# A one-core hybrid layer: the router's table of rows is summed on TensorE instead of scattered to memory

## The chip, the core and the metric

The kernel runs on one NeuronCore of a Trainium2 chip. A core has five engines with an instruction stream each (TensorE for matmuls, VectorE, ScalarE, GpSimd and SyncE, which here only issues DMAs), an on-chip memory of 128 partitions, eight banks that matmuls write to (PSUM), and 16 DMA engines. The metric is the device time of one execution in microseconds (us), the median of the runs.

## The reference

One layer: a mixer of sparse attention and mLSTM, cross attention into 256 memory tokens, then a hierarchical mixture of experts, and a last norm. The change is in the mixture of experts, of which this is the part that matters (512 tokens, D = 2048, 4 groups of 8 experts, hidden width 512):

```python
g_sel = jnp.argmax(g_logits, axis=-1)
e_logits = take_along_axis(e_logits, g_sel)                  # the 8 of the chosen group
top_p, top_local = lax.top_k(jax.nn.softmax(e_logits), 2)
gates = p_g * top_p / top_p.sum(-1, keepdims=True)
expert_id = g_sel[:, None] * 8 + top_local                   # 1024 pairs (token, expert)
row_tok = full(n_rows, N).at[row].set(stok)                  # pairs sorted into blocks by expert
row_w = zeros(n_rows).at[row].set(sw)
def expert_block(tok, e):
    xb = x_pad[tok]
    return (silu(xb @ w_gate[e]) * (xb @ w_up[e])) @ w_down[e]
y = segment_sum(y_rows * row_w, row_tok)
```

## The kernel before, in words

All stages up to the router stream their weights through a ring of four buffers and multiply them as sums of a high and a low part. The change touches the place where the router ends and the loop over experts begins.

Pairs are sorted into blocks of 64 slots. Block b belongs to expert b; 15 further blocks stand ready for experts with more than 64 pairs, so there are NB = 47 blocks. The table `slots` [128, 47, 4] holds for each slot (partition) and block (column) the token to gather, the row of `y_rows` to scatter to, and the gate. It is held twice, in partitions 0 to 63 and 64 to 127. A slot that no pair fills holds an index beyond the bounds of the gather and the scatter, which leave out such rows.

The router. TensorE makes the logits (`route`, L1007) and turns them (L1021). VectorE finds the two experts of each token, makes `one_hot` and `chose` (L1954), TensorE sums `chose` over the tokens ahead (L1027, L1030) into `rank` and `count`, and VectorE works out block and slot of each pair (L1958 to L1984). It writes a record (token, row, gate, 0) for each pair into `slot_new` and its place into `row_i` (L1987). GpSimd scatters these records into `slot_rows` in HBM with eight indirect DMAs (L634), over a table of empty slots that SyncE had stored there earlier (L480), and SyncE reads the table back twice (L533, semaphore `slot_land`).

The experts. For block b GpSimd copies a column of `slots` into `take_idx` (L647) and gathers 64 rows of `h_rows` into `xg` (L649). TensorE turns `xg` (L1037), ScalarE and VectorE write its high and low part (`rows_out`, L1450 and L1999), and TensorE multiplies by gate and up weights (L1052, L1053), then down. The result is scattered into `y_rows` (L661).

The weights of an expert come in 12 pieces of 1 MB: pieces 0 to 3 of gate, 4 to 7 of up, 8 to 11 of down. They land in `e_raw0` to `e_raw6`. ScalarE writes a rounded copy (`e_hi`, L1430), VectorE the rest (`e_lo`, L1916, called the subtraction below). Pieces 0 to 4 of expert 0 use `e_raw0` to `e_raw4`, pieces 5 to 7 use `e_raw0` to `e_raw2` again. SyncE issues a piece into a buffer only when VectorE has done the subtraction from it, and it issues in one fixed order, written out in the program: pieces 5, 6, 7 of expert 0, the two read-backs of the table, piece 9, then the pieces of expert 1, whose first goes into `e_raw0` and waits for the subtraction of piece 5. The order on every engine is the order of the code.

Of the kernel before, what the change touches and what calls it, by code (L numbers as in the profile page):

```python
# [18 lines left out]
F32 = mybir.dt.float32  # L19
F32R = mybir.dt.float32r  # L20
I32 = mybir.dt.int32
# [5 lines left out]
P = 128  # L27
# [21 lines left out]
OUT_OF_RANGE = 1 << 20  # L49
# [14 lines left out]
def layer(nc, x, mem, norm_mix_g, w_in, kv_norm_g, k_idx_norm_g, w_uk, w_uv, conv_w, conv_b, gate_b,  # L64
          ml_norm_g, w_out, norm_x_g, mem_norm_g, w_cq, w_ckv, w_co, norm_ffn_g, w_group, b_group,
          w_router, b_router, w_gate, w_up, w_down, final_norm_g, out):
    with ExitStack() as ctx:
# [87 lines left out]
        def small(name, shape, dt=F32):  # L155
# [33 lines left out]
        slot_none = small("slot_none", [2 * NB, BLOCK // 2 * 4], I32)  # L189
        slot_new = small("slot_new", [P, TT, 2, 4], I32)  # L190
# [8 lines left out]
        iota_b = small("iota_b", [1, MAX_MORE])  # L199
        r_bias = small("r_bias", [P, G + NE])  # L200
# [40 lines left out]
        row_i = small("row_i", [P, TT, 2], I32)  # L241
# [3 lines left out]

        h_rows = nc.dram_tensor("h_rows", (T, D), F32, kind="Internal").ap()
        y_rows = nc.dram_tensor("y_rows", (2 * T, D), F32, kind="Internal").ap()
        slot_rows = nc.dram_tensor("slot_rows", (NB * BLOCK, 4), I32, kind="Internal").ap()
# [42 lines left out]
        r_land, r_done, r_out, r_back, r_chose, r_neg, r_exp, r_rank, r_row, none_land, slot_store, slot_land = (  # L291
            sem(s) for s in ("r_land", "r_done", "r_out", "r_back", "r_chose", "r_neg", "r_exp", "r_rank",
                             "r_row", "none_land", "slot_store", "slot_land"))
# [112 lines left out]
        def _(sp):  # L406
# [72 lines left out]
            sp.wait_ge(route_consts, 1)  # L479
            sp.dma_start(slot_rows.rearrange("(p n) c -> p (n c)", p=2 * NB), slot_none[:, :]).then_inc(none_land, 16)  # L480
# [97 lines left out]
        def _(pool):  # L578
# [19 lines left out]
            pool.memset(slot_none[:, :], OUT_OF_RANGE).then_inc(route_consts, 1)  # L598
# [5 lines left out]
            pool.memset(slot_new[:, :, :, :], 0).then_inc(pool_own, 1)  # L604
# [7 lines left out]
            pool.iota(tok_f[:, :, :, 0], [[P, TT], [0, 2]], base=0, channel_multiplier=1,  # L612
                      allow_small_or_imprecise_dtypes=True).then_inc(pool_own, 1)
            pool.iota(tok_f[:, :, :, 1], [[P, TT], [T, 2]], base=0, channel_multiplier=1,
# [28 lines left out]
            def take(b):  # L643

                if not (isinstance(b, int) and b == 0):
                    pool.wait_ge(xg_turned, b)
                pool.tensor_copy(take_idx[:, :], slots[0:BLOCK, col(b), :].rearrange("s b c -> s (b c)")).then_inc(take_copied, 1)  # L647
                wait_alone(pool, take_copied, b + 1, slot_land, 32)
                pool.indirect_dma_start(  # L649
                    out=xg[:, :], out_offset=None, in_=h_rows[:, :],  # L650
                    in_offset=bass.IndirectOffsetOnAxis(ap=take_idx[:, 0:1], axis=0),
                    bounds_check=T - 1, oob_is_err=False).then_inc(xg_land, 16)

            def put(b):

                if not (isinstance(b, int) and b == 0):
                    wait_alone(pool, y_store, b * 16, slot_land, 32)
                pool.tensor_copy(put_idx[:, :], slots[0:BLOCK, col(b), :].rearrange("s b c -> s (b c)")).then_inc(put_copied, 1)
                pool.wait_ge(put_copied, b + 1)
                wait_alone(pool, y_out, b * 4 + 4, slot_land, 32)  # L660
# [31 lines left out]
        def _(pe):  # L692
# [320 lines left out]
            pe.wait_ge(route_consts, 2)  # L1013
# [17 lines left out]
            ins.then_inc(r_rank, 1)  # L1031

# [23 lines left out]
            def folded(b, u, out_, sem_):  # L1056

                wait_alone(pe, out_, b + 1, route_consts, 2)
# [61 lines left out]
        def _(act):  # L1120
# [291 lines left out]
            def e_split(b, r, more=False):  # L1412
# [3 lines left out]
                if first_ and r == 3:  # L1416
                    act.wait_ge(slot_land, 32)
# [25 lines left out]
            for r in range(3):  # L1443
                e_split(0, r)

# [76 lines left out]
        def _(dve):  # L1522
# [397 lines left out]
            dve.wait_ge(route_consts, 2)  # L1920
# [34 lines left out]
            for r in range(3):  # L1955
                e_split(0, r)
# [37 lines left out]
            dve.tensor_copy(more_i[:, :], more_f[:, :]).then_inc(more_done, 1)  # L1994

# [51 lines left out]
            dve.wait_ge(slot_land, 32)  # L2047
# [79 lines left out]
```

## Time and profile before

| | before |
|---|---|
| median of 3 runs | 2610.08 us (2609.06 to 2612.74) |
| the profiled execution, its own time | 2609.71 us |
| span from its first to its last instruction | 2607.9 us |
| TensorE busy | 2373.8 us, 91% |
| VectorE busy | 1530.6 us, 59% |
| ScalarE busy | 1214.9 us, 47% |
| GpSimd busy | 305.7 us, 12% |
| DMA, mean over the span | 223 GB/s |

The two halves differ. The dense stages up to some 1414 us are TensorE's; the expert loop runs from some 1500 to 2545 us, and there the DMA queue is full. The shares of the whole span mix both. What happens between them, where the router's table is made, is a stretch of some 50 us in which single waits can be followed.

### The profile page before, as it was taken

To read this page: it belongs to the slowest core of one execution; us is meant where nothing else is said; L and a number is where in the kernel's file an instruction comes from. 1 tells how busy PE (TensorE), PEld (TensorE's weight loads), DVE (VectorE), ACT (ScalarE), POOL (GpSimd) and SP (SyncE) were. 2 spreads that over 40 slices of the span, in tenths; PEclk is the share of its full clock that TensorE was granted. 3 is DMA by queue.
4 is the path that set the end of the run, shared out by engine and by line. 5 is a ranking of instruction groups with operands and counts; after the bars stand their busy time and mean duration, and the time that the engine had idled before them with its cause. 6 is when DMAs were issued, how large, how long until landed. Compare 5 with 4: busy or idle time off the path is not lost.

```text
span 2607.9 us, 31347 instructions
## 1 busy us (share of the span) xinstructions
PE 2373.8 (91%) x11141; PEld 1866.7 (72%) x11141; DVE 1530.6 (59%) x1704; ACT 1214.9 (47%) x1376; POOL 305.7 (12%) x182
## 2 busy tenths in 40 slices
PE   6999999989999999999998299999999999999990
PEld 6888588667889998885887276666666666666660
DVE  4322376564335543223223488888888888888875
ACT  4222333354323442223222266776776777776751
POOL 0000000000000000000000112222222222222222
PEclk9999999999999999999999699999999999999995
DMA  4333133202424653320433489999999999999985
GB/s 174 97 96 97 48 92 95 71 25 91 147 93 147 177 181 126 97 89 1 120 96 118 144 309 400 410 402 394 410 395 394 413 404 395 407 398 400 402 331 215
DMA packets 141965, 580.45 MB, mean 223 GB/s; under 512 B 24395, under 2 KB 26705, under 8 KB 86737
## 3 DMA queue, kind: packets, MB, share of 16 engines
q1 hardware_dynamic: 136528, 562.85, 57.9%
q0 software_dynamic: 5376, 16.81, 2.0%
q8 instruction: 36, 0.59, 0.1%
q14 instruction: 25, 0.20, 0.0%
HBM read 571.15 MB, written 25.23 MB: 229 GB/s over the span
## 4 chain that ended last, share of the span: by engine, by line
PE 61%; DMA 17%; DVE 12%; issue 5%; ACT 4%; POOL 0%; DVEq 0%; SPq 0%; ACTq 0%; POOLq 0%
PE psd L726 42%; DMA e_raw<-in_w_gate_dram 8%; DMA e_raw<-in_w_down_dram 7%; DVE e_lo L1916 5%; PE psx L1052 3%; PE psx L1053 3%; PE psd L1080 2%; ACT e_hi L1430 2%; DVE y_sb L2025 1%; PE psd L987 1%; PE psx L1037 1%; PE psx L968 1%; PE psx L762 1%; PE psx L1060 1%; ACT y_sb L1474 1%
## 5 line engine op out<-in xcount | busy, mean ns | idle before, releaser
L1916 DVE TENSOR_TENSOR e_lo<-e_raw,e_hi 128x2048 fp32r<-128x2048 f32 x320 | 721.2, 2286 | 138.3 <-ACT e_hi L1430 136.0
L1535 DVE TENSOR_TENSOR w_lo<-w_raw,w_hi 128x1024 fp32r<-128x1024 f32 (+1 forms) x240 | 291.0, 1213 | 642.4 <-ACT w_hi L1130 642.3
L1430 ACT ACTIVATE e_hi<-e_raw 128x2048 fp32r<-128x2048 f32 x320 | 602.1, 1912 | 88.3 <-DMA e_raw<-in_w_gate_dram 65.3
L1130 ACT ACTIVATE w_hi<-w_raw 128x1024 fp32r<-128x1024 f32 (+1 forms) x240 | 252.0, 1050 | 763.9 <-PE psd L726 763.9
L1052 PE MATMUL psx<-e_hi,xt_pair 128*128 128x512 f32 x1024 | 430.1, 420 | 67.1 <-DVE e_lo L1916 61.5
L1053 PE MATMUL psx<-e_lo,xt_pair 128*128 128x512 f32 x1024 | 418.2, 408 | 0.0
L726 PE MATMUL psd<-w_hi,act_hi 128*128 128x512 f32 (+1 forms) x832 | 320.7, 385 | 6.1 <-DVE act_lo L1591 2.0
L726 PE MATMUL psd<-w_hi,act_lo 128*128 128x512 f32 (+1 forms) x832 | 319.7, 384 | 0.0
L726 PE MATMUL psd<-w_lo,act_hi 128*128 128x512 f32 (+1 forms) x832 | 319.6, 384 | 0.0
L1052 PEld LDWEIGHTS psx<-e_hi,xt_pair 128*128 128x128 f32 x1024 | 204.1, 199 | 138.9 <-DVE e_lo L1916 90.8
L661 POOL DMA_INDIRECT y_rows<-y_sb,put_idx x32 | 208.6, 6517 | 588.8 <-DVE y_sb L2025 588.8
L1080 PE MATMUL psd<-e_raw,he 128*128 128x512 f32 x512 | 231.7, 595 | 3.4 <-DVE y_sb L2025 3.4
L1053 PEld LDWEIGHTS psx<-e_lo,xt_pair 128*128 128x128 f32 x1024 | 204.1, 199 | 41.7
L726 PE MATMUL psd<-act_hi,w_hi 128*128 128x512 f32 x576 | 224.2, 389 | 0.0
L726 PE MATMUL psd<-act_lo,w_hi 128*128 128x512 f32 x576 | 224.1, 389 | 0.0
L726 PE MATMUL psd<-act_hi,w_lo 128*128 128x512 f32 x576 | 224.1, 389 | 0.0
L726 PEld LDWEIGHTS psd<-w_hi,act_hi 128*128 128x128 f32 x832 | 156.8, 189 | 37.9 <-issue 2.9
L726 PEld LDWEIGHTS psd<-w_lo,act_hi 128*128 128x128 f32 x832 | 156.9, 189 | 29.8
L726 PEld LDWEIGHTS psd<-w_hi,act_lo 128*128 128x128 f32 x832 | 156.7, 188 | 30.0
L1080 PEld LDWEIGHTS psd<-e_raw,he 128*128 128x128 f32 x512 | 94.6, 190 | 98.6 <-issue 96.2
L726 PEld LDWEIGHTS psd<-act_hi,w_lo 128*128 128x128 f32 x576 | 108.1, 188 | 22.6
L726 PEld LDWEIGHTS psd<-act_hi,w_hi 128*128 128x128 f32 x576 | 108.1, 188 | 22.6 <-DVE w_lo L1535 0.4
(305 smaller groups left out, 2932.5 us busy)
## 6 DMA issues: line engine op xcount, KB each, us to landing
e_raw<-in_w_gate_dram SPq DMA_DIRECT2D x128, 1024.0 KB, 11.3
e_raw<-in_w_up_dram SPq DMA_DIRECT2D x128, 1024.0 KB, 7.9
e_raw<-in_w_down_dram SPq DMA_DIRECT2D x128, 1024.0 KB, 10.0
w_raw<-in_w_in_dram SPq DMA_DIRECT2D x72, 512.0 KB, 3.6
w_raw<-in_w_ckv_dram SPq DMA_DIRECT2D x64, 512.0 KB, 3.7
w_raw<-in_w_out_dram SPq DMA_DIRECT2D x32, 512.0 KB, 3.6
w_raw<-in_w_cq_dram SPq DMA_DIRECT2D x32, 512.0 KB, 3.6
w_raw<-in_w_co_dram SPq DMA_DIRECT2D x32, 512.0 KB, 3.6
```

The lines of the kernel that those rows point to most:

```text
L661: pool.indirect_dma_start(out=y_rows[:, :], out_offset=bass.IndirectOffsetOnAxis(ap=put_idx[:, 1:2], axis=0), in_=y_sb[:, :], in_offset=No ...
L726: ins = pe.matmul(o, a, c, start=(kt == 0 and q == 0), stop=(kt == KT - 1 and q == 2))
L762: ins = pe.transpose(psx[g][:, P * k:P * k + P], src[t % 2][:, kt * P:kt * P + P], ident[:, :])
L968: ins = pe.matmul(psx[n % 3][:, 0:N_MEM], x_q[:, 4 * h + d, P * i:P * i + P], x_k[:, 4 * h + d, :], start=(d == 0), stop=(d == 3))
L987: ins = pe.matmul(psd[d][:, :], x_v[:, m, c:c + P], xp_t[:, h % 2, m, :], start=(m == 0), stop=(m == MT - 1))
L1052: pe.matmul(psx[u][:, :], pair, e_hi[SLOT[r]][:, c], start=(q == 0 and k == 0), stop=False)
L1053: ins = pe.matmul(psx[u][:, :], pair, e_lo[SLOT[r]][:, c], start=False, stop=(q == 3 and k == 3))
L1080: ins = pe.matmul(psd[m][:, :], he[:, f, :], raw_at(b, r)[:, c], start=(f == 0), stop=False)
L1130: act.activation(w_hi[j % 2][:, :, 0:w], w_raw[j % 4][:, :, 0:w], ACT.Copy).then_inc(hi_done, 1)
L1430: act.activation(e_hi[n][:, :], raw_at(b, r)[:, :], ACT.Copy).then_inc(e_hi_done, 1)
L1535: dve.tensor_tensor(w_lo[j % 2][:, :, 0:w], w_raw[j % 4][:, :, 0:w], w_hi[j % 2][:, :, 0:w].bitcast(F32), ALU.subtract).then_inc(lo_done, 1)
L1916: dve.tensor_tensor(e_lo[n][:, :], raw_at(b, r)[:, :], e_hi[n][:, :].bitcast(F32), ALU.subtract).then_inc(e_lo_done, 1)
```

## The change

The table `slots` is no longer built in HBM. VectorE makes for each of the 8 groups of 128 pairs a 0/1 table of the slot (`slot_of`, 64 columns) and one of the block (`block_of`, 47 columns), and multiplies the latter by the token, the row and the gate (`slot_val`, 47 x 3 columns). TensorE sums slot_of^T x slot_val over the groups, once into bank 0 and once into bank 1. VectorE copies bank 0 into the lower half of `slots`, ScalarE bank 1 into the upper half. Token and row are kept as the number minus 2048, and 2048 is added at the copy, so that a slot without a pair holds 2048. The scatters, the store of empty slots, the read-backs and SyncE's waits for them are gone. Two of the three early subtractions (pieces 1 and 2 of expert 0) stand later: one ahead of the copy of bank 0, one behind it.

```diff
-OUT_OF_RANGE = 1 << 20
+OUT_OF_RANGE = 4 * T
@@ SyncE
-            sp.wait_ge(route_consts, 1)
-            sp.dma_start(slot_rows.rearrange("(p n) c -> p (n c)", p=2 * NB), slot_none[:, :]).then_inc(none_land, 16)
...
-            sp.wait_ge(slot_store, 16 * 2 * TT)
-            for k in range(2):
-                sp.dma_start(slots[BLOCK * k:BLOCK * k + BLOCK, :, :],
-                             slot_rows.rearrange("(b s) c -> s b c", s=BLOCK)).then_inc(slot_land, 16)
@@ GpSimd
-            pool.wait_ge(none_land, 16)
-            pool.wait_ge(r_row, 1)
-            for t in range(TT):
-                for k in range(2):
-                    pool.indirect_dma_start(
-                        out=slot_rows[:, :], out_offset=bass.IndirectOffsetOnAxis(ap=row_i[:, t, k:k + 1], axis=0),
-                        in_=slot_new[:, t, k, :], in_offset=None,
-                        bounds_check=NB * BLOCK - 1, oob_is_err=False).then_inc(slot_store, 16)
-            pool.wait_ge(slot_land, 32)
+            pool.wait_ge(slot_made, 2)
...
-                pool.tensor_copy(take_idx[:, :], slots[0:BLOCK, col(b), :].rearrange("s b c -> s (b c)")).then_inc(take_copied, 1)
+                pool.tensor_copy(take_idx[:, 0:2], slots[0:BLOCK, col(b), 0:2].rearrange("s b c -> s (b c)")).then_inc(take_copied, 1)
@@ TensorE, behind the matmuls of rank and count
+            pe.wait_ge(r_row, 1)
+            for bank in (0, 1):
+                for n in range(2 * TT):
+                    ins = pe.matmul(psx[bank][0:BLOCK, 0:3 * NB], slot_of[:, n, :],
+                                    slot_val[:, n, :, :].rearrange("p b c -> p (b c)"),
+                                    start=(n == 0), stop=(n == 2 * TT - 1))
+                ins.then_inc(slot_summed, 1)
@@ ScalarE, behind e_split(0, 0) to e_split(0, 2)
+            act.wait_ge(slot_summed, 2)
+            got = psx[1][0:BLOCK, 0:3 * NB].rearrange("s (b c) -> s b c", c=3)
+            act.activation(slots[BLOCK:P, :, 0:2], got[:, :, 0:2], ACT.Copy, bias=float(OUT_OF_RANGE)).then_inc(slot_high, 1)
+            act.activation(slots[BLOCK:P, :, 2].bitcast(F32), got[:, :, 2], ACT.Copy).then_inc(slot_high, 1)
@@ VectorE
-            for r in range(3):
-                e_split(0, r)
+            e_split(0, 0)
             dve.wait_ge(r_rank, 1)
...
-            link(dve.tensor_tensor(row_f[:, :, :], row_f[:, :, :], pos_q[:, :, :], ALU.subtract))
-            link(dve.scalar_tensor_tensor(row_f[:, :, :], row_f[:, :, :], float(BLOCK), pos[:, :, :], ALU.mult, ALU.add))
-            link(dve.tensor_copy(slot_new[:, :, :, 0:2], tok_f[:, :, :, :]))
-            link(dve.tensor_copy(slot_new[:, :, :, 2].bitcast(F32), gate[:, :, :]))
-            dve.tensor_copy(row_i[:, :, :], row_f[:, :, :]).then_inc(r_row, 1)
+            link(dve.scalar_tensor_tensor(slot_f[:, :, :], pos_q[:, :, :], -float(BLOCK), pos[:, :, :], ALU.mult, ALU.add))
+            flat = lambda ap: ap.rearrange("p t k -> p (t k)")
+            link(dve.tensor_tensor(slot_of[:, :, :], spread(iota_n[:, :], [P, 2 * TT, BLOCK], 1),
+                                   spread(flat(slot_f[:, :, :]), [P, 2 * TT, BLOCK], 2), ALU.is_equal))
+            link(dve.tensor_tensor(block_of[:, :, :], spread(iota_n[:, 0:NB], [P, 2 * TT, NB], 1),
+                                   spread(flat(row_f[:, :, :]), [P, 2 * TT, NB], 2), ALU.is_equal))
+            for c, val in enumerate((tok_f[:, :, :, 0], tok_f[:, :, :, 1], gate[:, :, :])):
+                ins = dve.tensor_tensor(slot_val[:, :, :, c], block_of[:, :, :],
+                                        spread(flat(val), [P, 2 * TT, NB], 2), ALU.mult)
+                if c < 2:
+                    link(ins)
+            ins.then_inc(r_row, 1)
...
+            e_split(0, 1)
+            dve.wait_ge(slot_summed, 1)
+            got = psx[0][0:BLOCK, 0:3 * NB].rearrange("s (b c) -> s b c", c=3)
+            dve.tensor_scalar(slots[0:BLOCK, :, 0:2], got[:, :, 0:2], float(OUT_OF_RANGE), None,
+                              ALU.add).then_inc(slot_made, 1)
+            dve.tensor_copy(slots[0:BLOCK, :, 2].bitcast(F32), got[:, :, 2]).then_inc(slot_made, 1)
+            e_split(0, 2)
...
-            dve.wait_ge(slot_land, 32)
+            dve.wait_ge(slot_high, 2)
```

On GpSimd an iota for `iota_n` (0 to 63 in each partition) takes the place of the memset of `slot_new`, the memset of `slot_none` is gone, and `tok_f` starts at minus 2048.

VectorE between the choice of experts and `rank`, before (`e_lo` with its number is the low part of a weight piece, `e_raw` the piece as it landed):

```order
L1954 TENSOR_TENSOR chose_214<-one_hot_213 128x128
L1916 TENSOR_TENSOR e_lo0_135<-e_raw0_123,e_hi0_130 128x2048
L1916 TENSOR_TENSOR e_lo1_136<-e_raw1_124,e_hi1_131 128x2048
L1916 TENSOR_TENSOR e_lo2_137<-e_raw2_125,e_hi2_132 128x2048
L1958 COPY rank_215<-psx0 128x128
L1959 COPY count_217<-psx1 128x32
```

In the changed kernel only the subtraction from `e_raw0` stands there. VectorE from the last lines of the router to the first block's low part (`xt_pair`), before:

```order
L1983 TENSOR_TENSOR row_f_226<-row_f_226,pos_q_224 128x8
L1984 SCALAR_TENSOR_TENSOR row_f_226<-row_f_226,pos_222 128x8
L1985 CAST slot_new_183<-tok_f_188 128x8x2
L1986 COPY slot_new_183<-gate_212 128x8
L1987 CAST row_i_228<-row_f_226 128x8
L1989 TENSOR_TENSOR more_cmp_230<-iota_b_192,more_end_220 1x480
L1991 TENSOR_REDUCE more_f_229<-more_cmp_230 1x15
L1992 TENSOR_SCALAR more_f_229<-more_f_229 1x15
L1993 COPY more_f_229<-more_end_220 1x1
L1994 CAST more_i_194<-more_f_229 1x16
L1999 TENSOR_TENSOR xt_pair_143<-psx2,xt_pair_143 128x8x64
```

The same stretch of the changed kernel, from the products on:

```order
L1992 TENSOR_TENSOR slot_val_232<-block_of_231,tok_f_186 128x376 x2
L1992 TENSOR_TENSOR slot_val_232<-block_of_231,gate_211 128x376
L1998 TENSOR_TENSOR more_cmp_229<-iota_b_190,more_end_219 1x480
L2000 TENSOR_REDUCE more_f_228<-more_cmp_229 1x15
L2001 TENSOR_SCALAR more_f_228<-more_f_228 1x15
L2002 COPY more_f_228<-more_end_219 1x1
L2003 CAST more_i_193<-more_f_228 1x16
L1919 TENSOR_TENSOR e_lo1_136<-e_raw1_124,e_hi1_131 128x2048
L2008 TENSOR_SCALAR slots_182<-psx0 64x47x2
L2010 COPY slots_182<-psx0 64x47
L1919 TENSOR_TENSOR e_lo2_137<-e_raw2_125,e_hi2_132 128x2048
L2016 TENSOR_TENSOR xt_pair_143<-psx2,xt_pair_143 128x8x64
```

The two subtractions now stand on both sides of the copies that GpSimd waits for. SyncE's queue, from piece 4 of expert 0 to the first piece of expert 1, before:

```order
L494 DMA e_raw4_127<-in_w_up_dram 128x2048
L494 DMA e_raw5_128<-in_w_down_dram 128x2048
L494 DMA e_raw0_123<-in_w_up_dram 128x2048
L494 DMA e_raw1_124<-in_w_up_dram 128x2048
L494 DMA e_raw2_125<-in_w_up_dram 128x2048
L533 DMA slots_184<-slot_rows 64x47x4 x2
L494 DMA e_raw6_129<-in_w_down_dram 128x2048
L494 DMA e_raw0_123<-in_w_gate_dram 128x2048
```

In the changed kernel the row of L533 is gone and all others stand as they do here; those into `e_raw1` and `e_raw2` wait for the subtractions that were moved.

## Rows read from the trace of the kernel before

**Rows 1.** Windows: busy us (instructions) by engine, granted clock, DMA share, GB/s.
```profile
1475.00:1495.00 20.00, 0.00 (x0) 0.00 (x0) 0.00 (x0) 0.00 (x0) 7.05 (x8) 0.50 0.39 72
...
1550.00:2500.00 950.00, 889.41 (x3721) 642.58 (x3720) 797.77 (x554) 666.92 (x553) 252.44 (x114) 0.97 1.01 401
```

**Rows 2.** Chain that ended last: start us, us, what.
```profile
1437.67 7.13 PE psd L1007 x64
...
1481.65 2.11 DMA slot_rows<-slot_new,row_i
...
1484.51 5.64 DMA slots<-slot_rows
...
1491.27 3.88 DMA xg<-h_rows,take_idx
1495.28 2.01 PE psx L1037 x16
...
1500.21 0.43 PE psx L1053
```

**Rows 3.** Timeline of VectorE: start us, us, line, operation, out<-in, shapes, [idle before].
```profile
1445.57 0.31 DVE L1922 TENSOR_TENSOR r_log<-psx,r_bias 128x144 f32<-128x144 f32 x1 [6.82 <-PE psx L1021]
...
1456.73 6.69 DVE L1916 TENSOR_TENSOR e_lo<-e_raw,e_hi 128x2048 fp32r<-128x2048 f32 x3
1463.34 0.28 DVE L1958 COPY rank<-psx 128x128 f32<-128x128 f32 x1
...
1463.88 0.42 DVE L1961 TENSOR_TENSOR full<-count,iota_m 128x256 f32<-128x256 f32 x1
...
1470.57 0.17 DVE L1983 TENSOR_TENSOR row_f<-row_f,pos_q 128x8 f32<-128x8 f32 x1
...
1471.47 0.64 DVE L1989 TENSOR_TENSOR more_cmp<-iota_b,more_end 1x480 f32<-1x480 f32 x1
...
1473.18 0.16 DVE L1994 CAST more_i<-more_f 1x16 int32<-1x16 f32 x1
...
1511.15 4.49 DVE L1916 TENSOR_TENSOR e_lo<-e_raw,e_hi 128x2048 fp32r<-128x2048 f32 x2 [3.61 <-ACT e_hi L1430]
```

**Rows 4.** Timeline of TensorE's matmuls.
```profile
1444.73 0.70 PE L1021 MATMUL psx<-ident,r_log_t 64*128 64x64 f32 x4
...
1461.16 1.90 PE L1030 MATMUL psx<-chose,ones_sq 128*128 128x32 f32 x8
```

**Rows 5.** Windows, narrow ones, columns as in rows 1.
```profile
1435.00:1445.00 10.00, 10.00 (x91) 9.48 (x88) 1.93 (x3) 1.95 (x6) 0.14 (x1) 1.00 1.01 425
...
1457.00:1463.00 6.00, 6.00 (x28) 5.92 (x28) 6.00 (x3) 0.73 (x1) 0.00 (x0) 0.50 0.48 167
...
1460.00:1461.00 1.00, 1.00 (x7) 1.00 (x6) 1.00 (x1) 0.00 (x0) 0.00 (x0) 0.50 0.90 172
...
1499.00:1503.00 4.00, 3.55 (x9) 2.81 (x10) 3.07 (x3) 3.00 (x2) 0.35 (x1) 0.50 0.27 72
```

**Rows 6.** Timeline of GpSimd.
```profile
1490.20 0.18 POOL L647 COPY take_idx<-slots 64x4 int32<-64x4 int32 x1 [7.58 <-DMA slots<-slot_rows]
1491.27 1.02 POOL L649 DMA_INDIRECT xg<-h_rows,take_idx  x1 [0.88 <-POOL take_idx L647]
...
1514.28 1.41 POOL L647 COPY take_idx<-slots 64x4 int32<-64x4 int32 x1 [14.93 <-PE psx L1037]
```

**Rows 7.** Timeline of SyncE's queue: DMA issues.
```profile
1459.05 4.73 SPq L494 DMA_DIRECT2D e_raw<-in_w_up_dram  x3
...
1507.57 8.91 SPq L494 DMA_DIRECT2D e_raw<-in_w_gate_dram  x4
```

**Rows 8.** Line L661, the scatter of results: ns min/median/max, first and last start.
```profile
L661 POOL DMA_INDIRECT y_rows<-y_sb,put_idx x32: 913/6892/6895, 1560.9 to 2550.5; - x32
```

**Rows 9.** Tile xg: from the gather's start to its landing.
```profile
DMA to landing us min/median/max: 3.9/8.0/9.5
```

**Rows 10.** The page's part 3, GpSimd's DMA queue: packets, MB, share.
```profile
q0 software_dynamic: 5376, 16.81, 2.0%
```

More of the change, by code:

```diff
@@ L199, in layer @@
         iota_b = small("iota_b", [1, MAX_MORE])
+        iota_n = small("iota_n", [P, BLOCK])
         r_bias = small("r_bias", [P, G + NE])
@@ L240, in layer @@
         row_t = small("row_t", [P, TT, 2])
-        row_i = small("row_i", [P, TT, 2], I32)
+        slot_f = small("slot_f", [P, TT, 2])
         more_f = small("more_f", [1, MAX_MORE + 1])
@@ L244, in layer @@
         assert low[0] <= 182.0, low
+        low[0] = 104.0
+        slot_of = small("slot_of", [P, 2 * TT, BLOCK])
+        block_of = small("block_of", [P, 2 * TT, NB])
+        slot_val = small("slot_val", [P, 2 * TT, NB, 3])
+        assert low[0] <= 112.0, low
         h_rows = nc.dram_tensor("h_rows", (T, D), F32, kind="Internal").ap()
         y_rows = nc.dram_tensor("y_rows", (2 * T, D), F32, kind="Internal").ap()
-        slot_rows = nc.dram_tensor("slot_rows", (NB * BLOCK, 4), I32, kind="Internal").ap()
         x_land = [sem(f"x_land{t}") for t in range(TT)]
@@ L290, in layer @@
                              "xo_hi", "xo_lo"))
-        r_land, r_done, r_out, r_back, r_chose, r_neg, r_exp, r_rank, r_row, none_land, slot_store, slot_land = (
+        r_land, r_done, r_out, r_back, r_chose, r_neg, r_exp, r_rank, r_row, slot_summed, slot_made, slot_high = (
             sem(s) for s in ("r_land", "r_done", "r_out", "r_back", "r_chose", "r_neg", "r_exp", "r_rank",
-                             "r_row", "none_land", "slot_store", "slot_land"))
+                             "r_row", "slot_summed", "slot_made", "slot_high"))
         more_done, route_consts = sem("more_done"), sem("route_consts")
@@ L597, in _ @@
             pool.wait_ge(x_prob, 16)
-            pool.memset(slot_none[:, :], OUT_OF_RANGE).then_inc(route_consts, 1)
             pool.memset(before[:, :], 1.0).then_inc(pool_own, 1)
@@ L603, in _ @@
             pool.memset(ones32[:, :], 1.0).then_inc(pool_own, 1)
-            pool.memset(slot_new[:, :, :, :], 0).then_inc(pool_own, 1)
+            pool.iota(iota_n[:, :], [[1, BLOCK]], base=0, channel_multiplier=0,
+                      allow_small_or_imprecise_dtypes=True).then_inc(pool_own, 1)
             pool.iota(iota_e[:, :], [[1, NE]], base=0, channel_multiplier=0,
@@ L610, in _ @@
                       allow_small_or_imprecise_dtypes=True).then_inc(pool_own, 1)
-            pool.iota(tok_f[:, :, :, 0], [[P, TT], [0, 2]], base=0, channel_multiplier=1,
+            pool.iota(tok_f[:, :, :, 0], [[P, TT], [0, 2]], base=-OUT_OF_RANGE, channel_multiplier=1,
                       allow_small_or_imprecise_dtypes=True).then_inc(pool_own, 1)
-            pool.iota(tok_f[:, :, :, 1], [[P, TT], [T, 2]], base=0, channel_multiplier=1,
+            pool.iota(tok_f[:, :, :, 1], [[P, TT], [T, 2]], base=-OUT_OF_RANGE, channel_multiplier=1,
                       allow_small_or_imprecise_dtypes=True).then_inc(pool_own, 1)
@@ L656, in put @@
                 if not (isinstance(b, int) and b == 0):
-                    wait_alone(pool, y_store, b * 16, slot_land, 32)
-                pool.tensor_copy(put_idx[:, :], slots[0:BLOCK, col(b), :].rearrange("s b c -> s (b c)")).then_inc(put_copied, 1)
+                    wait_alone(pool, y_store, b * 16, slot_made, 2)
+                pool.tensor_copy(put_idx[:, 0:2], slots[0:BLOCK, col(b), 0:2].rearrange("s b c -> s (b c)")).then_inc(put_copied, 1)
                 pool.wait_ge(put_copied, b + 1)
-                wait_alone(pool, y_out, b * 4 + 4, slot_land, 32)
+                wait_alone(pool, y_out, b * 4 + 4, slot_made, 2)
                 pool.indirect_dma_start(
@@ L1012, in _ @@
             pe.wait_ge(r_land, 4 * 16)
-            pe.wait_ge(route_consts, 2)
+            pe.wait_ge(route_consts, 1)
             for t in range(TT):
@@ L1056, in folded @@
             def folded(b, u, out_, sem_):
-                wait_alone(pe, out_, b + 1, route_consts, 2)
+                wait_alone(pe, out_, b + 1, route_consts, 1)
                 for f in range(FT):
@@ L1416, in e_split @@
                 if first_ and r == 3:
-                    act.wait_ge(slot_land, 32)
+                    act.wait_ge(slot_made, 2)
                     act.wait_ge(more_done, 1)
@@ L1919, in _ @@
             dve.wait_ge(r_land, 64)
-            dve.wait_ge(route_consts, 2)
+            dve.wait_ge(route_consts, 1)
             dve.wait_ge(r_back, 1)
```

4 lines of the change are left out of this document (1 added, 3 removed).

## The prediction

> **What bounds the kernel now.** I read the stages first. From 1550 to 2500 us the DMA engines' busy share is 1.01, at 401 GB/s, while VectorE, ScalarE and TensorE each leave some room [rows 1]. That is the expert loop, bound by its 12 MB of weights per expert. Between 1475 and 1495 us TensorE, VectorE and ScalarE all stand at 0.00 [rows 1]: a hole. Then the chain of waits through that hole [rows 2]: eight scatters on GpSimd, the last landing at 1483.76; SyncE's issue of the read-back; the read-back of the table until 1490.15; GpSimd's copy and the first gather (xg), landed at 1495.15; TensorE at 1495.28. Last the queue that feeds the loop: SyncE issues the first weight of expert 1 only at 1507.57 [rows 7], after the subtraction for e_raw0 of expert 0's second round, which hangs on TensorE's first matmuls. So everything from the first gather on is one chain, and whatever is taken from the hole moves the restart of the weight stream and, with DMA full behind it, the end. The ring holds the same pieces before the restart in both kernels, so nothing is prefetched that could absorb the shift.
>
> **The change, part by part.** I follow the new chain with clock times of this trace.
>
> Start: three subtractions stand on VectorE between chose and rank, 6.69 us from 1456.73, and rank starts at 1463.34 [rows 3]. But the last rank matmul starts as part of a row of 1461.16 + 1.90, so it ends at 1463.06 [rows 4]; VectorE needs 0.14 us after TensorE (1445.57 against 1444.73 + 0.70) [rows 3, 4]. With two subtractions moved away rank starts at 1463.20: moving them earns 0.14 us, no more, since they lay beside TensorE's work. (If TensorE were quicker, it would earn more; it isn't.)
>
> VectorE's table: up to the removed subtraction (L1983, 1470.57 [rows 3]) nothing changes, so at 1470.43. The scalar_tensor_tensor stays: 0.20, to 1470.63. The first 0/1 table has 128x512 elements, the second 128x376, and three products of 128x376. The rows are 256 elements in 0.42 and 480 in 0.64 [rows 3]: 0.98 ns an element, so 0.67 and 0.54 and, with 0.03 to the next that waits for it, 0.70 and 0.57. Sum 0.70 + 4 x 0.57 = 2.98: tables done at 1473.61. The nearest rows write one element beside the next; the products write every third. I take the plain price; the other end is twice it for the three products, 1.6 us more; nothing can make them faster than 0.42 each, 0.4 less. The removed casts and copies (0.9 us of small instructions) are in this difference of clock times.
>
> TensorE: 16 matmuls with 141 columns moving, 64 wide. A plain f32 matmul with 128 columns, also 64 wide, shows as two instructions, 7.13 / 64 = 0.111 us each [rows 2], at a granted clock of 1.00 [rows 5]. Before the change the granted clock is 0.50 from 1457 through 1463 although TensorE is busy in all of it, and still 0.50 from 1499 to 1503 [rows 5], that is 1.2 GHz. So 0.111 x 141/128 x 2 = 0.245 each; the eight of the first bank are 16 instructions, 3.92 us. Start 1473.66, end 1477.58, and 0.2 us until the last is through: 1477.8. Ends: 2.0 us if the clock were full, and no row suggests dearer than 0.245. Bank 1, until 1481.7, is for ScalarE's copy and hides behind the gather.
>
> VectorE meanwhile does the more_ instructions, 1471.47 to 1473.34 [rows 3], 1.87 us, thus 1473.6 to 1475.4, then the second subtraction, 2.23 us, to 1477.7. So it is free as bank 0 comes: evictions start at 1477.9. They have 64x94 and 64x47 elements; the 128x128 one of rank takes 0.28 [rows 3], so 0.25 and 0.20 are taken: slots ready at 1478.35.
>
> GpSimd: this is where I part from the obvious sum. Right behind the evictions VectorE runs the third subtraction, with nothing to wait for: 2.3 us, to 1480.6. GpSimd's 64x4 copy took 0.18 us when VectorE was idle (1490.20), but 1.41 us, from 1514.28 to 1515.69, when VectorE was in its subtractions of 1511.15 + 4.49 = 1515.64 [rows 3, 6]. It ended with VectorE. The scatter of y_rows shows the same: median 6.89 us, shortest 0.91 [rows 8], the last of the kernel, which has no subtraction beside it. So the first copy (or, if that slips in, the gather behind it) waits to about 1480.6: a loss of 2.1 us against the copy's own 0.18. The Trainium skill, page "SBUF — State Buffer", section "Who interferes with whom", says a VectorE instruction with two SBUF inputs holds off a GpSimd instruction that reads SBUF, for the whole instruction. By that rule this placement costs the 2.1 us; without it the forecast would be 2599.7. The trace agrees (1.41 against 0.18 us).
>
> Gather: from the copy's end to the DMA instruction 0.89 us (1490.38 to 1491.27 [rows 6]), so 1481.5. Landing took 3.9 us here and 8.0 in the median with the weight stream full [rows 2, 9]. Now SyncE no longer waits for the table but for the moved subtractions: of the three pieces that it issued from 1459.05 [rows 7], the first stays there, the second goes at 1477.7 and the third at 1480.6, followed by the first down piece for e_raw6, each 1 MB. A piece flows about 1 us after its issue (1459.05, then a DMA share of 0.90 from 1460) [rows 5, 7]. Two pieces and the gather's 0.26 MB (16.81 MB in 64 transfers [rows 10]) take 2.36 / 0.401 = 5.9 us from 1481.6, so all is through by 1487.5, 6.0 us after the gather's start. I take 5.4 us: landing 1486.9, ends 3.9 and 8.0. The Trainium skill, page "DMA: Bandwidth & Descriptors", section "Queues, rings and completion order", says a DMA engine takes turns between queues, a packet at a time. By that the small gather would hardly wait for the pieces, near 4.6 us, and the time would be 0.8 us lower; the 8.0 us row speaks against it.
>
> From there nothing changes: TensorE starts at 1487.0 instead of 1495.28, **8.3 us earlier**, and so does the restart (1499.3). The held-back pieces have landed by then, and are first read after it. The rest costs nothing: ScalarE's two evictions start at 1481.8 and have until 1486.9 under the gather, 2.5 us each for what VectorE does in 0.28; the memset and the store of empty slots and the new iota lie long before, where GpSimd stands idle between its constants and the router. If ScalarE's evictions lost that cover, each would add its own time to VectorE's wait.
>
> Sum: the profiled execution took 2609.71 us; less 8.3 is 2601.4. The median of the runs shown is 0.4 higher, 2610.08, so I forecast 2601.8. Against a spread of 2609.06 to 2612.74 I take 0.2% (5.2 us) as what can be told from no change.
>
> **The rivals.**
> Quick gather, no hold: copy at 1478.4 and landing 3.9 us after the DMA instruction give 1483.3, 11.9 us earlier; if the slot matmuls also leave the clock full for the first gate matmuls, which now take 0.43 us a piece at 0.50 [rows 2, 5], e_hi for e_raw0 no longer waits for them: 1.3 us more. Time 2597 to 2598. For it: the first gather took 3.88 us [rows 2]. Against: the 1.41 us row and the pieces now sent beside it. Chance 0.18.
> Slow gather: 8.0 us as in the loop, with the products dearer: 2604.4 to 2606. For it: landing median 8.0 [rows 9]. Against: the ring is nearly empty here, and 6.0 us move all that is there. Chance 0.18.
> Hidden anyway: the end is set by something that doesn't start from the first gather. The time stays 2608 to 2610. For it: only that TensorE is busy 889 of 950 us in the loop [rows 1]; but its work too starts from the gather. Chance 0.06.
> Slower: empty slots. Only 1024 of the loop's 2048 slots are filled, and today's 16.81 MB on GpSimd's queue [rows 10] are just 1024 rows of 8 KB, twice: empty ones move nothing. Now an empty slot is a sum of 0 plus 2048 instead of 2^20. If such rows were moved after all, 16.8 MB more at 0.401 MB/us is 42 us in a full stream: 2643. It decides from a third of the empty rows on, since 13.5 us would undo the gain and pass the bound. Against: 2048 lies beyond both limits (511 and 1023). Chance 0.03, and 0.01 for other losses in the loop, which need 0.44 us for each of 31 passes.
>
> **How the numbers follow.** Forecast 2601.8, chance 0.54, its own range 2599.5 to 2603.8 (tables -0.4 to +1.6, gather -0.8 to +0.6, median's own wander 1 us). With both gather rivals the range is 2597 to 2606. Faster by over 0.2% is below 2604.9: 0.54 + 0.18 + two thirds of the slow gather, 0.12, is 0.84. Within: 0.12. Slower: 0.04.
>
> **What would show it.** In the profile after: no scatters to slot_rows and no read-back; rank starts 0.1 to 0.2 us after the last rank matmul; r_row about 3 us after the subtraction's old place; 32 slot matmul instructions of some 0.245 us spacing at clock 0.50; GpSimd's first copy about 2 us long, ending with VectorE's third subtraction; the gather landing 5 to 6 us after its start; SyncE's first expert-1 piece at about 1499; q0 still 16.8 MB. Wrong it would be if the copy takes 0.18 us (then about 2599.5), if bank 0 comes clearly later than 1478, or if the restart moves by 8 and the end doesn't.

## The result, and the profile after

The changed kernel takes 2607.09 us (median of 22 runs, 2600.66 to 2615.64) beside 2611.66 us for the kernel before (22 runs, 2607.64 to 2619.16). The ratio is 0.9983, with a 95% interval of 0.9975 to 0.9991: 4.4 us less, between 2.3 and 6.5. That is faster, but by less than the 0.2% that the prediction took as what can be told, and about half of the forecast 8.3 us; the forecast was 2601.8 us with a range of 2597 to 2606. The profiled execution took 2605.82 us.

From the page of the kernel after, part 3:

```profile
q0 software_dynamic: 5120, 16.79, 2.0%
```

GpSimd's queue moves 16.79 MB where it moved 16.81 [rows 10]: empty slots still move nothing, so that rival is out. The windows (columns as in [rows 1]):

```profile
1478.00:1479.00 1.00, 1.00 (x7) 0.99 (x6) 1.00 (x1) 0.00 (x0) 1.00 (x1) 0.69 0.79 123
1482.00:1483.00 1.00, 0.00 (x0) 0.00 (x0) 0.00 (x0) 0.00 (x0) 0.21 (x1) 0.52 0.94 369
...
1550.00:2500.00 950.00, 889.19 (x3731) 643.25 (x3730) 798.71 (x556) 668.57 (x558) 248.37 (x114) 0.97 1.01 402
```

The loop is what it was (402 against 401 GB/s [rows 1]). Where the hole stood, DMA is now busy (0.94 at 1482), and that is where the result is decided. The chain of waits through the place, to be read against [rows 2]:

```profile
1472.73 0.67 DVE slot_val L1992
1473.44 4.04 PE psx L1026 x16
1477.50 0.25 DVE slots L2008
1477.96 2.15 POOL take_idx L637
1480.22 0.84 issue
1481.06 8.36 DMA xg<-h_rows,take_idx
1489.56 2.02 PE psx L1035 x16
...
1494.50 0.43 PE psx L1051
...
1498.76 0.43 PE psx L1051
1499.19 0.25 PE psx L1050
```

The scatters and the read-back are gone. TensorE sums bank 0 in 4.04 us, GpSimd's copy takes 2.15 where it took 0.18 [rows 6], and the gather takes 8.36 us where it took 3.88 [rows 2]. VectorE's timeline around it (answers to [rows 3]):

```profile
1456.25 2.29 DVE L1919 TENSOR_TENSOR e_lo<-e_raw,e_hi 128x2048 fp32r<-128x2048 f32 x1
1462.61 0.29 DVE L1960 COPY rank<-psx 128x128 f32<-128x128 f32 x1 [4.07 <-PE psx L1020]
...
1470.04 0.69 DVE L1987 TENSOR_TENSOR slot_of<-iota_n,slot_f 128x512 f32<-128x512 f32 x1
1470.76 0.55 DVE L1989 TENSOR_TENSOR block_of<-iota_n,row_f 128x376 f32<-128x376 f32 x1
1471.35 1.35 DVE L1992 TENSOR_TENSOR slot_val<-block_of,tok_f 128x376 f32<-128x376 f32 x2
...
1475.06 2.27 DVE L1919 TENSOR_TENSOR e_lo<-e_raw,e_hi 128x2048 fp32r<-128x2048 f32 x1
...
1477.67 0.22 DVE L2010 COPY slots<-psx 64x47 f32<-64x47 f32 x1
1477.79 2.27 DVE L1919 TENSOR_TENSOR e_lo<-e_raw,e_hi 128x2048 fp32r<-128x2048 f32 x1
```

VectorE now idles 4.07 us ahead of rank, waiting for TensorE. GpSimd's timeline shows its copy in the shadow of the last subtraction (1477.96 + 2.14 = 1480.10, and 1477.79 + 2.27 = 1480.06):

```profile
1477.96 2.14 POOL L637 COPY take_idx<-slots 64x2 int32<-64x2 int32 x1 [31.29 <-DVE slots L2010]
1481.06 1.15 POOL L639 DMA_INDIRECT xg<-h_rows,take_idx  x1 [0.96 <-POOL take_idx L637]
```

SyncE's queue (DMA issues, answering [rows 7]) sends three pieces of 1 MB just ahead of that gather, and restarts at 1501.85 instead of 1507.57:

```profile
1477.36 3.06 SPq L496 DMA_DIRECT2D e_raw<-in_w_up_dram  x2
1480.46 0.43 SPq L496 DMA_DIRECT2D e_raw<-in_w_down_dram  x1
1501.85 0.33 SPq L496 DMA_DIRECT2D e_raw<-in_w_gate_dram  x1
```

Last the DMA queues in two windows, 1481.0 to 1485.5 (first row) and 1485.5 to 1489.5 us (packets, MB, share):

```profile
q1 hardware_dynamic: 248, 1.77, 100.1%
...
q1 hardware_dynamic: 79, 0.52, 46.5%
q0 software_dynamic: 80, 0.27, 24.5%
```

In the first window the weight queue (q1) has the engines wholly, and the gather's queue (q0) moves nothing. All 0.27 MB of the gather flow in the second.

The gather's queue is silent at first even when nothing is beside it. Here are the views of e1, one of the experiments below, from the start of its gather, 1479.3 to 1481.1 us (first row) and 1481.1 to 1482.7 us (second row), and of the kernel before from 1491.3 to 1493 us (third row), whose gather starts at 1491.27:

```profile
DMA packets 0, 0.00 MB, mean 0 GB/s; under 512 B 0, under 2 KB 0, under 8 KB 0
...
q0 software_dynamic: 80, 0.27, 60.4%
...
q1 hardware_dynamic: 90, 0.69, 97.2%
```

So a gather with nothing beside it moves no packet for 1.8 us, moves all of them in the next 1.6, and lands after 4.0. In the kernel before, 0.69 MB of a weight piece filled those silent 1.7 us and cost nothing: its gather took 3.88 us.

**Times along the chain, predicted and measured.** The block chose starts on VectorE at 1456.53 before and 1456.04 after, in code that both share; so 0.49 is added to each time of after.

| step (us, in the clock of before) | predicted | measured | off by |
|---|---|---|---|
| rank starts | 1463.20 | 1463.10 | -0.1 |
| tables done | 1473.61 | 1473.88 | +0.3 |
| slots evicted | 1478.35 | 1478.38 | 0.0 |
| GpSimd's copy ends | 1480.6 | 1480.59 | 0.0 |
| gather starts | 1481.5 | 1481.55 | 0.0 |
| gather landed | 1486.9 | 1489.91 | +3.0 |
| SyncE restarts with expert 1 | 1499.3 | 1502.34 | +3.0 |
| VectorE first scales an up result (1518.99 before) | 1510.7 | 1514.59 | +3.9 |

### The profile page after: what moved, and what is told of

It reads as the page before. It is cut to its first block, busy times and chain, and to the rows that moved or that the text cites. A ratio compares the mean times of both kernels' runs of the same rounds, so it can differ in the third digit from the quotient of the medians.

```text
span 2604.1 us, 31395 instructions
## 1 busy us (share of the span) xinstructions
PE 2380.2 (91%) x11173; PEld 1870.8 (72%) x11173; DVE 1533.2 (59%) x1707; ACT 1216.1 (47%) x1378; POOL 293.1 (11%) x173
## 3 DMA queue, kind: packets, MB, share of 16 engines
q0 software_dynamic: 5120, 16.79, 2.0%
## 4 chain that ended last, share of the span: by engine, by line
PE 60%; DMA 18%; DVE 13%; issue 5%; ACT 4%; POOL 0%; DVEq 0%; SPq 0%; ACTq 0%; POOLq 0%
PE psd L716 42%; DMA e_raw<-in_w_gate_dram 9%; DMA e_raw<-in_w_down_dram 7%; DVE e_lo L1919 6%; PE psx L1050 2%; PE psx L1051 2%; ACT e_hi L1428 2%; PE psd L1078 2%; DVE y_sb L2042 1%; PE psd L977 1%; PE psx L1035 1%; PE psx L958 1%; ACT y_sb L1477 1%; PE psx L1058 1%; PE psx L752 1%
## 6 DMA issues: line engine op xcount, KB each, us to landing
e_raw<-in_w_gate_dram SPq DMA_DIRECT2D x128, 1024.0 KB, 12.1
```

## The experiments

The profiled executions are compared by the time from chose's start. It started anywhere from 1454.4 to 1463.8 us in these executions, through code that all kernels share, so spans alone tell little; behind it the chain is steady. "First scaling" is the last row of the table above. Ratios are against the kernel before, timed in the same session, and are over all timed runs; "as us" is the ratio in microseconds, and "shift" is the first scaling against that of the kernel before. The shift lies within the interval of the ratio in every row but e5 (-12.0, interval -11.8 to -5.2).

| kernel | gather took | landed | first scaling | shift | ratio, 95% interval | as us |
|---|---|---|---|---|---|---|
| before | 3.88 | 38.62 | 62.46 | | | |
| after | 8.36 | 33.38 | 58.06 | -4.4 | 0.9983 (0.9975 to 0.9991) | -4.4 |
| e1_subs_early | 3.99 | 27.28 | 51.56 | -10.9 | 0.9953 (0.9940 to 0.9967) | -12.3 |
| e2_pieces_after_gather | 4.03 | 29.06 | 52.53 | -9.9 | 0.9959 (0.9945 to 0.9973) | -10.7 |
| e3_subs_early_pieces_late | 8.77 | 32.07 | 55.78 | -6.7 | 0.9979 (0.9965 to 0.9993) | -5.5 |
| e4_before_subs_late | 3.78 | 41.69 | 65.67 | +3.2 | 1.0010 (0.9999 to 1.0022) | +2.6 |
| e5_fill_before_gather | 4.13 | 26.97 | 50.47 | -12.0 | 0.9967 (0.9955 to 0.9980) | -8.6 |
| e6_fill_before_rank | 3.95 | 26.77 | 50.40 | -12.1 | 0.9957 (0.9944 to 0.9970) | -11.2 |
| e7_fill_rank_subs_late | 3.97 | 25.19 | 48.92 | -13.5 | 0.9936 (0.9923 to 0.9949) | -16.7 |
| e8_fill_all | 4.02 | 22.62 | 46.60 | -15.9 | 0.9951 (0.9937 to 0.9965) | -12.8 |
| after_again | 8.46 | 33.49 | 58.13 | -4.3 | 0.9985 (0.9973 to 0.9997) | -3.9 |
| e1_again | 4.04 | 26.88 | 50.44 | -12.0 | 0.9956 (0.9941 to 0.9971) | -11.5 |
| e7_again | 3.88 | 25.16 | 48.84 | -13.6 | 0.9943 (0.9927 to 0.9959) | -14.9 |
| e8_again | 4.19 | 24.43 | 48.49 | -14.0 | 0.9957 (0.9942 to 0.9972) | -11.2 |

**e1_subs_early: the new table, with the subtractions where they were.**

```
-            e_split(0, 0)
+            for r in range(3):
+                e_split(0, r)          # ahead of the wait for rank, as before
...
-            e_split(0, 1)              # behind more_i
...
-            e_split(0, 2)              # behind the slots copies
```

> The changed kernel with the two moved subtractions back in their old place, beside TensorE's rank matmuls. In the changed kernel the first gather landed 33.4 us after chose began (before: 38.6). Theory A (the gather lost 4.4 us to the weight pieces that the late subtractions release beside it, and GpSimd's copy lost 2.0 us to the third subtraction): copy 0.18 us, gather 3.9 to 4.2 us, landing 27.0 us after chose, so 6.4 us before the changed kernel and 11.6 before the kernel before; time 0.9957 of before or a little under. Rival B (the gather is slow because of what is new ahead of it, not because of the pieces): gather again 8 us, landing 31 us after chose. Rival C (the subtractions were in the way of the rank step): landing later than 33.4.

Measured 0.9953. The chain, then GpSimd:

```profile
1479.31 3.99 DMA xg<-h_rows,take_idx
```

```profile
1478.17 0.18 POOL L637 COPY take_idx<-slots 64x2 int32<-64x2 int32 x1 [31.53 <-DVE slots L2010]
```

With VectorE idle the copy takes 0.18 us, with no piece behind it the gather takes 3.99, and rank comes only 0.24 us later (6.81 us from chose; 6.57 in the kernel after). So the table alone is worth 11 to 12 us, and the move of the subtractions gives more than half of that back.

**e2_pieces_after_gather: only the pieces held until the gather has landed.** These are 6 and 7, and piece 9, which stands behind them in SyncE's order.

```
-            for r in (5, 6, 7):
+            gate_up_piece(0, 5, 0)
+            sp.wait_ge(xg_land, 16)
+            for r in (6, 7):
```

> The changed kernel, but SyncE holds pieces 6, 7 and 9 of expert 0 until the first gather has landed; the subtractions stay late. A: GpSimd's copy still 2.1 us, held by the third subtraction, but the gather 3.9 to 4.2 us: landing 28.9 us after chose, 4.5 us before the changed kernel; the restart of the weight stream is not later than that, since the held pieces (7.5 us of transfer) are through before it. Time 4 us under the changed kernel, 0.9965 of before. B: gather 8 us, landing 33.4, time as the changed kernel. Rival D (the pieces are missed later): gather 4 us but restart or the step behind it waits for pieces 6 and 7, and nothing is gained.

Measured 0.9959. The chain:

```profile
1476.30 2.15 POOL take_idx L639
...
1479.40 4.03 DMA xg<-h_rows,take_idx
```

The copy is held as in the kernel after, the gather is quick. Nothing but the place of the three pieces was changed: their company costs the gather 4.3 us.

**e3_subs_early_pieces_late: the pieces sent late though the subtractions are early.** That is e1 with `sp.wait_ge(slot_summed, 1)` between piece 5 and pieces 6 and 7.

> The changed kernel with the two subtractions early, but SyncE issues pieces 6, 7 and 9 only when bank 0 of the table is summed, so that they flow beside the gather. A: copy 0.18 us, gather about 8 us, since 3.3 MB at 0.4 MB/us from about 1 us after the issue are all through only then: landing 31.1 us after chose. B: as in the run with the subtractions early, whatever that shows. If the gather takes 3.9 to 5 us here, the pieces are not the cause.

Measured 0.9979. GpSimd's copy takes 0.18 us again. SyncE's queue, then the chain:

```profile
1477.66 0.80 SPq L496 DMA_DIRECT2D e_raw<-in_w_up_dram  x2
1478.50 0.43 SPq L496 DMA_DIRECT2D e_raw<-in_w_down_dram  x1
```

```profile
1479.26 8.77 DMA xg<-h_rows,take_idx
```

The gather's 8.77 us without any subtraction near it also clears VectorE of its delay. The four kernels make a square. Landing after chose: neither cost 27.28, the held copy alone (e2) 29.06, the pieces alone (e3) 32.07, both (after) 33.38. The two costs are 1.8 and 4.8 us, together 6.1. They don't have to add up exactly: between the gather's start and its landing 2.91 MB of the pieces flow in e3 and 2.25 in the kernel after, and with late subtractions rank comes 0.24 us sooner.

**e4_before_subs_late: the kernel before, with only the subtractions moved,** as `e_split(0, 1)` and `e_split(0, 2)` behind more_i.

> The kernel before with nothing but two subtractions moved, behind the more_ instructions (the table still goes through memory). A: rank starts 0.1 to 0.2 us earlier and nothing else: the subtractions and the pieces that they release lie beside the scatters, 10 us ahead of the gather, and the time is that of before within 1 us (ratio 0.999 to 1.001). Rival C (moving them is worth something by itself): 2 us or more faster. Rival E (the pieces or the subtractions slow the scatters or the read-back): scatters last landing over 0.5 us later, time slower by that.

Measured 1.0010, with an interval that just reaches 0.9999, so the time alone doesn't tell it from the kernel before. In the trace the landing comes 3.1 us later, which is rival E and not the expected "nothing else". VectorE, then GpSimd:

```profile
1472.71 4.47 DVE L1916 TENSOR_TENSOR e_lo<-e_raw,e_hi 128x2048 fp32r<-128x2048 f32 x2
```

```profile
1473.41 4.63 POOL L634 DMA_INDIRECT slot_rows<-slot_new,row_i  x1 [0.31 <-issue]
1478.34 0.97 POOL L634 DMA_INDIRECT slot_rows<-slot_new,row_i  x1 [0.30 <-issue]
```

A scatter that takes 0.97 us is held for 4.63, past the end of the subtractions at 1477.18. So it is not only a copy that they hold, but an indirect DMA instruction as well.

**e5_fill_before_gather: e1 and work for TensorE under the gather,** to see whether the clock of the first gate matmuls can be kept up:

```
+            for _ in range(12):
+                pe.matmul(psx[2][0:64, 0:P], ones_sq[:, 0:64], ones_sq[:, :], start=True, stop=True)
```

> The changed kernel with the subtractions early (as in the run above), and 12 matmuls of constants (out 64x128, result unused) on TensorE between the sum of the table and the turn of the first block, about 2.7 us of the 3.3 us in which TensorE waits for the gather. In the changed kernel the first gate matmuls run at clock 0.50 for 12 instructions (before: 8), which cost 0.8 us of the gain; with the subtractions early it is 13. Theory A2 (what TensorE does ahead decides that clock): the first gate matmuls show 0.23 us spacing instead of 0.43, the restart of the weight stream comes 1.3 us earlier against chose (39.7 to 38.4 us) and the first scaling of up 2 us earlier (51.6 to 49.6); time 2 us under the run without the filling. Rival: the clock falls or stays low whatever stands there, and nothing moves; or the filling overruns the landing and costs up to 0.5 us.

Measured 0.9967: no gain over e1, so theory A2 isn't borne out. The fill (1483.73 + 2.78) ends before the gate matmuls start at 1491.97, and they start at half clock again, with 5 rows 0.43 us apart; e1 showed 9, but 5 when it was run again, without any fill. (The 13 of the expectation takes in 4 rows of a later stretch at half clock, from 1513 us on.)

**e6_fill_before_rank: e1 and 44 such matmuls ahead of the wait for chose.** This asks what ends the rank step: TensorE at half clock, or the subtractions.

> Subtractions early, and 44 such matmuls ahead of the rank step, in TensorE's wait of 11.4 us for chose. If they keep the clock at 1.00 the rank matmuls end 3.1 us after their start instead of 6.2. Theory F (the prediction's reading that the early subtractions were free only because the rank step is slow): rank still starts 6.7 us after chose, since three subtractions of 6.7 us now stand last, and the time is that of the run with the subtractions early. Rival: the rank copy starts 3.5 us after chose, so the subtractions were never what it waited for; then the time falls by 3 us.

Measured 0.9957, as e1. TensorE, then VectorE:

```profile
1466.36 1.09 PE L1022 MATMUL psx<-chose,ones_sq 128*128 128x32 f32 x8
```

```profile
1463.76 0.29 DVE L1959 TENSOR_TENSOR chose<-one_hot 128x128 f32<-128x128 f32 x1
1463.97 6.69 DVE L1921 TENSOR_TENSOR e_lo<-e_raw,e_hi 128x2048 fp32r<-128x2048 f32 x3
1470.58 0.28 DVE L1963 COPY rank<-psx 128x128 f32<-128x128 f32 x1
```

The rank matmuls end 3.7 us after chose starts (1467.45), where they took 6.5 [rows 3, 4], but rank still comes at 6.82, behind the three subtractions. Both end at the same time by chance in the kernel before, and each hides what the other would bring.

**e7_fill_rank_subs_late: the moved subtractions where they help.** The kernel after with that fill ahead of chose, the last subtraction behind `dve.wait_ge(xg_land, 16)`, and SyncE's pieces 6 and 7 behind `sp.wait_ge(xg_land, 16)`.

> The same 44 matmuls ahead of the rank step, with one subtraction early, the second behind the more_ instructions as in the changed kernel, the third behind the landing of the first gather, and SyncE holding pieces 6, 7 and 9 until that landing. F: rank starts 3.4 us after chose instead of 6.6, GpSimd's copy 0.18 us, the gather 4 us: landing 24.0 us after chose (27.3 with the subtractions early, no filling), time about 3 us under that run. If the late third subtraction stands in the way of the first block's low part, 0 to 1 us of it goes again. Rival: no gain over the run with the subtractions early, if the clock does not hold.

Measured 0.9936, and 0.9943 in the repeat. VectorE, then GpSimd, then the chain:

```profile
1455.93 0.29 DVE L1961 TENSOR_TENSOR chose<-one_hot 128x128 f32<-128x128 f32 x1
...
1460.85 0.29 DVE L1964 COPY rank<-psx 128x128 f32<-128x128 f32 x1 [2.43 <-PE psx L1024]
...
1481.15 2.29 DVE L1923 TENSOR_TENSOR e_lo<-e_raw,e_hi 128x2048 fp32r<-128x2048 f32 x1 [5.20 <-DMA xg<-h_rows,take_idx]
```

```profile
1476.01 0.18 POOL L639 COPY take_idx<-slots 64x2 int32<-64x2 int32 x1 [29.47 <-DVE slots L2014]
```

```profile
1477.15 3.97 DMA xg<-h_rows,take_idx
```

Rank comes 4.92 us after chose instead of 6.57, the copy is free and the gather alone. The landing comes 25.2 us after chose and not 24.0 as expected, since the clock that the fill kept up was lost halfway through the rank step (granted clock 1.00 from 1457 to 1458 us, 0.55 from 1458 to 1459). Still this has the lowest time of the versions run: 15 to 17 us less than before, 13.5 of them on the chain in the trace. The fill does no work of the kernel's; it is there for the clock alone.

**e8_fill_all: fills in three places, both subtractions behind the landing.** 44 matmuls ahead of chose, 44 ahead of the tables, 12 behind the sum; `e_split(0, 1)` behind the landing, `e_split(0, 2)` behind the low part of the first block's rows (`rows_out(0)`).

> TensorE filled in all three waits of the router (44 matmuls ahead of the rank step, 44 ahead of the table, 12 ahead of the first turn); one subtraction early, the second behind the gather's landing, the third behind the first block's low part. Expected by theory A2 and F together: rank 3.4 us after chose, bank 0 summed in 2.0 instead of 4.0 us, copy 0.18, gather 4 us: landing 22 us after chose; gate matmuls at 0.23 us. The two late subtractions cost 1 to 1.5 us in front of the restart. Restart 34 us after chose against 39.7 in the run with the subtractions early; time 5 us under that run, 0.9935 of before. Rival: the restart is held by the late subtractions and the gain over the run with two of the three changes is nil.

Measured 0.9951 and 0.9957, where 0.9935 was expected. The landing is 0.7 and 2.6 us earlier than in e7, but the times are not better; the intervals of the two overlap, so that they are not told apart, and whether something is given back later stays open.

**The repeats** of four kernels in a session of their own:

> The changed kernel once more, beside the three below on one chip. From the chain (chose to the first scaling of up 58.06 us against 62.46 before): 0.9983 of before. The first gather again 8 to 9 us.

> The changed kernel with the subtractions early, once more: 6.5 us under the changed kernel (chain 51.56 against 58.06), 0.9958 of before. The clock of the first gate matmuls may move it by 1 us.

> TensorE filled ahead of the rank step, subtractions late, pieces behind the gather, once more. Chain 48.92 us, 13.5 under before: 0.9948. It measured 0.9936 the first time; if the chain is all, 0.994 to 0.995 again. Whether the clock holds through the rank step (4.9 or 3.7 us) moves it by 1.2 us.

> TensorE filled in all three waits, once more. Its chain is the shortest, 46.60 us, 2.3 us under the one above, yet it measured 0.9951 against 0.9936; in the profiled execution chose came 6 us later and the loop took 1009 instead of 1004 us. If that was chance: 0.994 or lower now, not slower than the run above. If the filling costs something in the loop or ahead of the router, it is slower again by 0.1% or more and the loop again near 1009 us.

Every gather repeats within 0.2 us (8.46, 4.04, 3.88, 4.19). What varies is the clock of the first gate matmuls and, in e8, the rank step (5.02 us from chose where it was 3.71).

## Why the prediction was wrong

**Right: the chain, and all of it up to the gather's start.** The stages, the hole and the rule that everything from the first gather on moves together held: the landing came 5.24 us earlier, the restart 5.23, and the chain's shift of 4.4 us lies in the measured interval of 2.3 to 6.5 (that its middle is 4.4 too is luck; the repeat gave 3.9). Moving the two subtractions away from rank earned 0.24 us, forecast 0.14. The products cost 0.69 each where 0.57 was taken, 0.35 us in the sum, inside its bounds; a later start of the sum and a sum of 4.04 + 0.06 against 4.12 us leave the eviction on time. ScalarE's evictions (0.25 us each) were hidden.

**Right: the held copy.** 2.14 us, ending 0.04 us behind the subtraction, forecast 2.1. e2 shows the same 2.14 with a quiet DMA, e1, e3 and e7 0.18 with a quiet VectorE. The Trainium skill, page "SBUF — State Buffer", section "Who interferes with whom", has a VectorE instruction with two inputs in SBUF contend with a GpSimd instruction that reads SBUF; these runs agree. The same section infers that this form spares GpSimd's descriptor generation; e4's scatter instruction took 4.63 us, 0.97 elsewhere, so an indirect DMA instruction as a whole is not spared. Whether it is held as it reads its indices, which lie in SBUF, or as it makes descriptors isn't shown.

**Wrong: the gather's 5.4 us.** This is the step that failed, mis-sized by 3.0 us: 8.36 were measured. The prediction named 8.0 as the gather's upper end, but its own range allowed only +0.6 us for it. The byte count was nearly right: 2.56 MB flowed from 1481.0 to 1489.5, against 2.36 taken. Two things were wrong in turning it into time. First, I let the gather land 0.6 us before the end of the traffic; it landed 0.5 us behind the end, for no packet of either queue starts after 1488.9. Second, I let all bytes flow at the loop's 0.401 MB/us and be through 6.0 us after the gather's start; it took 7.8. The pieces did flow so (0.393 until 1485.5), but then the two queues together keep the engines only partly busy (46.5 + 24.5%, 0.197 MB/us).

Against a gather with nothing beside it the 4.4 us that it lost are two losses. Its queue moved nothing for 4.4 us where e1's is silent for 1.8, so 2.6 us are a later first packet; then its 0.27 MB took 3.4 us beside the end of the pieces where e1's took 1.6, and 1.8 us are a slower flow. e2 and e3 show the cause from both sides: 4.03 us with the pieces held back, 8.77 with them put back beside it. The 8.0 of [rows 9] was the nearest row, and I argued it away with the nearly empty ring. The rival by the page "DMA: Bandwidth & Descriptors" of the Trainium skill, section "Queues, rings and completion order", that a DMA engine takes turns between its queues, gave about 4.6 us; the trace shows no packet of the gather for 4.4 us and a landing after 8.36, and the measurement decides. Why the gather's packets don't get their turn sooner isn't shown, nor why the engines aren't full behind 1485.5.

**Wrong: "From there nothing changes", 0.84 us.** Of the 5.24 us at the landing 4.40 were left at the first scaling. The gate matmuls at half clock are 4 more than before: 0.43 us apart until 1499.19, 5.5 us after their start, then 0.23 apart. In the kernel before the chain ([rows 2] has its first such piece) changes at 1503.20, 3.75 us after their start at 1499.45:

```profile
1502.77 0.43 PE psx L1053
1503.20 0.24 PE psx L1052
```

4 x 0.2 us is the 0.8. The granted clock of after in a window of either level, as 0.50 stood until 1503 in [rows 5]:

```profile
1493.00:1498.00 5.00, 4.27 (x10) 3.43 (x11) 4.07 (x3) 3.70 (x3) 0.63 (x1) 0.50 0.22 54
...
1499.00:1500.00 1.00, 1.00 (x6) 0.82 (x5) 0.48 (x2) 0.49 (x1) 0.00 (x0) 0.95 0.00 0
```

It isn't a set price: two executions of e1 had 9 and 5 such rows, two of after 11 and 10. What sets it stays open.

**The sum as it came out:** -8.3, + 3.1 at the landing (3.0 of them the gather), + 0.8 for the clock, is -4.4. The slow-gather rival, given 0.18, took 8.0 us for the gather and came nearest; it had the products dearer by up to 1.6 us, and they were by 0.35. With 2604.4 to 2606 us it too lies below the 2607.09 measured. The forecast also stood on a median of three runs, 2610.08; over 22 it is 2611.66. On the first base the measured gain would have given 2605.7, within the range of 2597 to 2606; on the second it is 2607.1, outside. Either way the gather's term is off by 3.0 us.

**What the prediction passed over:** it worked out that the moved subtractions would gain 0.14 us at rank and cost 2.1 at the copy, and that they release two pieces beside the gather, but priced the change as a whole. Taken apart, as e1 did, the edit is a gain of 11 to 12 us and a loss of 6 to 8.

## What to carry to other kernels

When an instruction is moved, list what it releases as well as what it waits for: a subtraction that was free beside a slow step released 3 MB of transfers right ahead of a gather of 0.27 MB on which everything waited, and doubled it from 4.0 to 8.4 us. Don't price a small transfer behind a queue of large ones by its own size, nor let it land ahead of them: here 2.56 MB would have been through in 6.4 us at the loop's rate, and the gather took 8.4. Look in the trace for the same transfer in the same company (here the 8.0 us of the loop), and count only what is still to flow once its own queue would start: the 0.69 MB in the first 1.7 us of the gather before cost nothing. And keep two-input VectorE work out of the moments in which GpSimd makes or sends indices, unless the step ahead of it really is made shorter by the move, which [rows 3] and [rows 4] together can tell beforehand.

## What the runs showed of the hardware that was not expected

- A GpSimd gather of 0.27 MB landed in 3.8 to 4.2 us in 11 executions, 9 with no pieces beside it and 2 (before and e4) with the end of one piece in its first 2 us, and in 8.4 to 8.8 in 3 with 2 to 3 MB beside it. In the kernel after its queue moved nothing while the weight queue held the engines at 100.1%.
- VectorE's subtractions hold an indirect DMA instruction of GpSimd: 4.63 us instead of 0.97.
- TensorE's clock behind a wait of 1.70 us for chose held through the rank step in e6 (matmuls over 3.7 us after chose) and in e8, and fell within it in e7 and in the repeats of e7 and e8. In e7:

```profile
1457.41 0.39 PE L1021 MATMUL psx<-chose,before 128*128 128x32 f32 x2
1457.63 1.05 PE L1021 MATMUL psx<-chose,ones_sq 128*128 128x32 f32 x6
1458.49 0.61 PE L1021 MATMUL psx<-chose,before 128*128 128x32 f32 x2
```

Two matmuls of the same form take 0.39 us at 1457.41 and 0.61 at 1458.49. The fill ahead was the same in all of them; why the clock held in some only isn't known.
